# Two-block transformer on one core: the order of loads, roundings and first products at launch

**Profiler page.** One profiled execution on the slowest core, in us unless ns is written; L12 is line 12 of the kernel. 1 busy time (PEld: TensorE's weight loads), 2 busy tenths in 40 slices (PEclk: granted clock), 3 DMA queues, 4 the chain that ended last, 5 costly groups with the idle time before them and its releaser, 6 DMA issues.

```text
span 1031.0 us, 14573 instructions
## 1 busy us (share of the span) xinstructions
PE 969.9 (94%) x5806; PEld 753.1 (73%) x5806; DVE 635.1 (62%) x1248; ACT 378.1 (37%) x589; POOL 70.4 (7%) x111
## 2 busy tenths in 40 slices
PE   4999999999999999999999999999888999999963
PEld 4868889999999868889999997966777354444321
DVE  5898679888865798679898846553566601111102
ACT  5323634343523333634443435444814131111101
POOL 0202000000000002000100001000641000000000
PEclk9999999999999999999999999999999999999987
DMA  9622375766553623386877564222078889999992
GB/s 362 269 97 110 136 316 213 286 233 255 178 221 127 241 83 128 125 360 260 351 292 318 195 260 149 82 83 81 1 322 372 351 343 382 421 421 404 411 422 108
DMA packets 30151, 251.87 MB, mean 244 GB/s; under 512 B 3856, under 2 KB 3984, under 8 KB 5648
## 3 DMA queue, kind: packets, MB, share of 16 engines
q1 hardware_dynamic: 30096, 251.14, 61.3%
HBM read 250.08 MB, written 1.05 MB: 244 GB/s over the span
## 4 chain that ended last, share of the span: by engine, by line
PE 86%; DMA 5%; DVE 3%; ACT 3%; issue 1%; POOL 1%; SPq 0%; DVEq 0%; POOLq 0%
PE bank L728 18%; PE bank L730 17%; PE bank L729 17%; PE bank L1342 10%; PE bank L719 9%; PE bank L1358 5%; DMA m<-in_experts 4%; PE bank L1313 1%; DMA m<-in_w_in 1%; PE bank L1295 1%; PE bank L748 1%; PE bank L1104 1%; PE bank L736 1%; ACT m L1670 1%; DVE w_l L1848 0%
## 5 line engine op out<-in xcount | busy, mean ns | idle before, releaser
L728 PE MATMUL bank<-h_h,fw_h 128*128 128x256 f32 x704 | 195.2, 277 | 2.2 <-issue 2.2
L730 PE MATMUL bank<-h_h,fw_l 128*128 128x256 f32 x704 | 195.0, 277 | 0.0
L729 PE MATMUL bank<-h_l,fw_h 128*128 128x256 f32 x704 | 194.9, 277 | 0.0
L2065 DVE TENSOR_TENSOR fw_l<-blocks_w,fw_h 128x1024 fp32r<-128x1024 f32 x132 | 156.2, 1218 | 3.1 <-ACT fw_h L1537 3.1
L728 PEld LDWEIGHTS bank<-h_h,fw_h 128*128 128x128 f32 x704 | 132.2, 188 | 4.7 <-issue 3.0
L729 PEld LDWEIGHTS bank<-h_l,fw_h 128*128 128x128 f32 x704 | 132.3, 188 | 1.7
L730 PEld LDWEIGHTS bank<-h_h,fw_l 128*128 128x128 f32 x704 | 132.3, 188 | 0.0
L1537 ACT ACTIVATE fw_h<-blocks_w 128x1024 fp32r<-128x1024 f32 x132 | 129.7, 1050 | 4.3 <-DMA blocks_w<-in_ffn 4.3
L1560 ACT ACTIVATE acts<-bank 128x256 f32<-128x256 f32 x44 | 16.9, 385 | 200.9 <-PE bank L730 200.9
L2108 DVE SCALAR_TENSOR_TENSOR m<-m,scratch 128x512 f32<-128x512 f32 x128 | 90.1, 745 | 0.0
L1342 PE MATMUL bank<-m,scratch 128*64 128x512 f32 (+2 forms) x272 | 80.0, 625 | 8.3 <-DMA blocks_w<-in_experts 6.4
(11 more groups left out here) (402 smaller groups left out, 1808.1 us busy)
## 6 DMA issues: line engine op xcount, KB each, us to landing
m<-in_experts SPq DMA_DIRECT2D x51, 1024.0 KB, 11.2
blocks_w<-in_ffn SPq DMA_DIRECT2D x22, 2048.0 KB, 7.7
blocks_w<-in_experts SPq DMA_DIRECT2D x42, 1024.0 KB, 10.0
m<-in_w_ada SPq DMA_DIRECT2D x24, 1024.0 KB, 8.1
m<-in_w_in SPq DMA_DIRECT2D x11, 2048.0 KB, 9.4
blocks_w<-in_ffn SPq DMA_DIRECT2D x22, 1024.0 KB, 4.9
m<-in_w_out SPq DMA_DIRECT2D x6, 2048.0 KB, 7.4
blocks_w<-in_w_in SPq DMA_DIRECT2D x2, 2048.0 KB, 20.2
```

Source lines behind the costliest of these rows:

```text
L728: pe.matmul(out_, xh, wh, start=first and i == 0, stop=False, skip_group_check=True)
L729: pe.matmul(out_, xh, wl, start=False, stop=False, skip_group_check=True)
L730: ins = pe.matmul(out_, xl, wh, start=False, stop=last and i == n - 1, skip_group_check=True)
L2065: dve.tensor_tensor(fw_l[:, slot, at], blocks_w[:, slot, at], f32(fw_h[:, 1 - slot, at]), ALU.subtract)\
```

**Starting point.**

| what | value |
|---|---|
| median of 3 runs | 1034.55 us (1030.39 to 1034.56) |
| the profiled execution | 1032.75 us, span 1031.0 us |
| TensorE busy | 969.9 us (94% of the span) |
| VectorE busy | 635.1 us (62%) |
| ScalarE busy | 378.1 us (37%) |
| chain that ended last | PE 86%, DMA 5%, DVE 3%, ACT 3% |

**Reference program.**

```python
def hybrid_layer(x, g_mix, w_in, ..., w_out, g_ffn, w_gate, w_up, w_down):
    h = rmsnorm(x, g_mix)
    z = h @ w_in
    (a_b, a_c, a_h, g_u, g_v, q, k, v, q_idx, k_idx, w_idx, d_a, d_g) = jnp.split(z, cuts, axis=-1)
    y_a = short_conv_mixer(a_b, a_c, a_h, w_conv_a)
    y_b = gmlp_mixer(g_u, g_v, gmlp_ln_g, gmlp_ln_b, w_s, b_s)
    y_c = dsa_mixer(q, k, v, q_idx, k_idx, w_idx)
    y_d = conformer_conv_mixer(d_a, d_g, w_conf, b_conf, conf_ln_g, conf_ln_b)
    x = x + jnp.concatenate([y_a, y_b, y_c, y_d], axis=-1) @ w_out
    hf = rmsnorm(x, g_ffn)
    return x + (jax.nn.silu(hf @ w_gate) * (hf @ w_up)) @ w_down

def first_block(x, ...):
    for l in range(DEPTH):          # DEPTH = 2
        x = hybrid_layer(x, ...)
    return rmsnorm(x, g_final)

def reference(...):
    x = first_block(x, ...)
    return second_block(x, ...)     # modulation, mLSTM and Fourier mixer, 16 experts
```

**Modification.** The constants come in two transfers: the identity and the rotary tables (columns up to `K_CC`) at the place of the old one, and the rest behind the `qk` weights. Each tile of `x` has a semaphore of its own. The `kwi` weights are issued behind `dadg`. ScalarE rounds the four pieces of the rows before the quarters of `dadg`, and VectorE takes their low parts in that order too. In the first layer `dg` and `da` are computed together, quarter by quarter of the weights' rows, by `split_by_pieces`. TensorE first makes ten products of a zeroed tile that nothing reads. Waits for the constants are moved to where each part is first read.

```diff
--- before.py
+++ after.py
@@ -506,7 +506,8 @@
         filled = [sem(f"filled{n}") for n in range(8)]
         drained = [sem(f"drained{n}") for n in range(8)]
         dve_step, pool_step, passed = sem("dve_step"), sem("pool_step"), sem("passed")
-        const_in, x_in, prm2_in = sem("const_in"), sem("x_in"), sem("prm2_in")
+        ident_in, tables_in, prm2_in = sem("ident_in"), sem("tables_in"), sem("prm2_in")
+        x_in, warm_ready = [sem(f"x{t}_in") for t in range(NT)], sem("warm_ready")
         prm_in, rows_ws_in, kwi_in, ab_in = sem("prm_in"), sem("rows_ws_in"), sem("kwi_in"), sem("ab_in")
         ah_in = sem("ah_in")
         m_in = [sem(f"m{n}_in") for n in range(4)]
@@ -556,8 +557,8 @@
         @block.sync
         def _(sp):
             for t in range(NT):
-                sp.dma_start(x[:, t, :], a["x"][t * P:(t + 1) * P, :]).then_inc(x_in, 16)
-            sp.dma_start(const[:, :], a["const"]).then_inc(const_in, 16)
+                sp.dma_start(x[:, t, :], a["x"][t * P:(t + 1) * P, :]).then_inc(x_in[t], 16)
+            sp.dma_start(const[:, 0:K_CC], a["const"][:, 0:K_CC]).then_inc(ident_in, 16)
             for l in range(DEPTH):
                 res = layer_results(l)
 
@@ -580,14 +581,15 @@
                                          a["w_ada"][4 + b // 2 * 2 + j, :, half]).then_inc(ada_in[b % 2], 16)
 
                 sp.dma_start(prm[:, :], a["prm"][l]).then_inc(prm_in, 16)
-                sp.dma_start(kwi_w[:, :, :].rearrange("p k n -> p (k n)"), w_in("kwi")).then_inc(kwi_in, 16)
                 if l == 0:
                     sp.dma_start(m[:, 2, :], w_in("dadg")).then_inc(m_in[2], 16)
-                else:
+                sp.dma_start(kwi_w[:, :, :].rearrange("p k n -> p (k n)"), w_in("kwi")).then_inc(kwi_in, 16)
+                if l:
                     sp.wait_ge(ada_step, ADA_STEPS * l)
                 sp.dma_start(m[:, 0, :], w_in("vqi")).then_inc(m_in[0], 16)
                 if l == 0:
                     sp.dma_start(m[:, 1, :], w_in("qk")).then_inc(m_in[1], 16)
+                    sp.dma_start(const[:, K_CC:], a["const"][:, K_CC:]).then_inc(tables_in, 16)
                 sp.dma_start(lnrow.rearrange("p r n -> p (r n)"), a["gmlp_ln"][l].partition_broadcast(P)).then_inc(rows_ws_in, 16)
                 sp.dma_start(wsT.rearrange("p h n -> p (h n)"), a["w_s"][l]).then_inc(rows_ws_in, 16)
                 if l == 0:
@@ -750,7 +752,10 @@
                 if len(which) and which[-1] == (31 if l == 0 else 15):
                     mod.done(ins, "mod")
 
-            pe.wait_ge(const_in, 16)
+            pe.wait_ge(warm_ready, 1)
+            for _ in range(10):
+                pe.matmul(bank[7][:, 0:T], hT[:, 0, 0:P], hT[:, 0, :], start=True, stop=True)
+            pe.wait_ge(ident_in, 16)
             for l in range(DEPTH):
                 res = layer_results(l)
 
@@ -763,6 +768,7 @@
                         if l and name == "tx1":
                             modulation_sums(l - 1, range(12 + 4 * t, 16 + 4 * t))
                         if name == "tx2":
+                            pe.wait_ge(tables_in, 16)
                             res.room(pe, "tx2_11")
                             unread(bank[7], (3, 2)[t])
                         pe.wait_ge(xn_ready, ready + t)
@@ -819,6 +825,23 @@
                         ins = chain(to(job)[:, g * T:(g + 1) * T], [(wk[:, k, at], hT[:, k, :]) for k in range(KD)])
                     res.done(ins, job)
 
+                def split_by_pieces(jobs, high, low, ready):
+
+                    wh, wl = split_view(high, low)
+                    for job, _ in jobs:
+                        res.room(pe, job)
+                    for g in range(2):
+                        for sub in range(4):
+                            if g == 0:
+                                pe.wait_ge(in_lo, ready + sub + 1)
+                            for job, c0 in jobs:
+                                at = slice(c0 + g * P, c0 + (g + 1) * P)
+                                ins = split_chain(to(job)[:, g * T:(g + 1) * T],
+                                                  [((wh[:, k, at], wl[:, k, at]), (h1_h[:, k, :], h1_l[:, k, :]))
+                                                   for k in (2 * sub, 2 * sub + 1)], sub == 0, sub == 3)
+                                if (g, sub) == (1, 3):
+                                    res.done(ins, job)
+
                 def split_features(job, high, low, c0):
                     wh, wl = split_view(high, low)
                     res.room(pe, job)
@@ -829,9 +852,12 @@
                     res.done(ins, job)
 
                 pe.wait_ge(h1_ready, 4 * l + 4)
-                pe.wait_ge(in_lo, IN_SUBS * l + DADG + 4)
-                split_features("dg", w_l[:, 3, :], w_l[:, 2, :], T)
-                split_features("da", w_l[:, 3, :], w_l[:, 2, :], 0)
+                if l == 0:
+                    split_by_pieces((("dg", T), ("da", 0)), w_l[:, 3, :], w_l[:, 2, :], DADG)
+                else:
+                    pe.wait_ge(in_lo, IN_SUBS * l + DADG + 4)
+                    split_features("dg", w_l[:, 3, :], w_l[:, 2, :], T)
+                    split_features("da", w_l[:, 3, :], w_l[:, 2, :], 0)
                 pe.wait_ge(in_lo, IN_SUBS * l + VQI + 4)
                 for t in range(NT):
                     split_tokens("vqi", vqi_h[:, :], w_l[:, 0, :], t)
@@ -1428,7 +1454,6 @@
                     act.activation(high[:, at], m[:, s, at], ACT.Copy).then_inc(w2_hi, 1)
 
             act.wait_ge(half_ready, 1)
-            act.wait_ge(x_in, 16 * NT)
             for l in range(DEPTH):
                 res = layer_results(l)
 
@@ -1452,16 +1477,18 @@
                         act.activation(dst[:, at], src[:, at], ACT.Copy).then_inc(in_hi, 1)
 
 
-                squares(lambda t: act.wait_ge(drained[2 * t + 1], l * LAY.count[2 * t + 1] + 1))
                 if l == 0:
-                    act.wait_ge(m_in[2], 16)
-                    rounded_in(w_l[:, 3, :], m[:, 2, :], range(4))
+                    squares(lambda t: act.wait_ge(x_in[t], 16))
+                else:
+                    squares(lambda t: act.wait_ge(drained[2 * t + 1], l * LAY.count[2 * t + 1] + 1))
                 for n in range(4):
                     t, b = n // 2, n % 2
                     part = (slice(None), slice(4 * b, 4 * b + 4), slice(t * P, (t + 1) * P))
                     res.arrived(act, f"tx1_{t}{b}")
                     act.activation(h1_h[part], hT[part], ACT.Copy).then_inc(h1_rounded, 1)
                 if l == 0:
+                    act.wait_ge(m_in[2], 16)
+                    rounded_in(w_l[:, 3, :], m[:, 2, :], range(4))
                     act.wait_ge(m_in[0], 16)
                     rounded_in(vqi_h, m[:, 0, :], range(4))
                 act.wait_ge(m_in[1], 32 * l + 16)
@@ -1798,7 +1825,7 @@
         @block.vector
         def _(dve):
             dve.memset(half[:, :], -0.5).then_inc(half_ready, 1)
-            dve.wait_ge(const_in, 16)
+            dve.memset(hT[:, 0, :], 0.0).then_inc(warm_ready, 1)
 
             def rest_of_columns(s, high, subs=range(4)):
 
@@ -1816,9 +1843,12 @@
                 dve.tensor_copy(modc[:, 2 * l, :, rows], got[:, 0])
                 job.moved(dve.scalar_tensor_tensor(modc[:, 2 * l + 1, :, rows], got[:, 1], 1.0, gain, ALU.add, ALU.mult), "mod")
 
+            dve.wait_ge(ident_in, 16)
             for l in range(DEPTH):
                 res = layer_results(l)
                 S = Steps(dve, dve_step, l * DVE_STEPS)
+                if l:
+                    dve.wait_ge(tables_in, 16)
 
                 def to(job):
                     return bank[LAY.at[job][0]]
@@ -1863,11 +1893,10 @@
                 dve.wait_ge(prm_in, 16 * l + 16)
                 for n in range(4):
                     gained_piece("tx1", C_GMIX, hT, n)
-                if l == 0:
-                    rest_of_dadg(0)
                 for n in range(4):
                     rest_of_h1(n)
                 if l == 0:
+                    rest_of_dadg(0)
                     rest_of_vqi(0)
                 else:
                     modulation(0)
@@ -2544,7 +2573,6 @@
                 pool.sem_inc(drained[n], 1)
             pool.sem_inc(block_used[1], 1)
             pool.wait_ge(half_ready, 1)
-            pool.wait_ge(const_in, 16)
 
             def root(S, dst, src, n, scale, eps, ready):
 
```

**Forecast.** The launch was taken as bound by serial preparation, not arithmetic: the first split job moves from 23.5 us to near 18.3 (17.2 to 19.3), a gain of 5.2 us, less little. Predicted 1029.2 us, range 1025.5 to 1032.5.

**After the run.** Faster: a run takes 0.61% less time than it did.

| | before | after |
|---|---|---|
| median | 1034.07 us (1030.39 to 1034.56, 6 runs) | 1025.8 us (1024.21 to 1027.71, 6 runs) |
| ratio after to before | | 0.9939, 95% interval 0.9923 to 0.9955 |
| span of the profiled execution | 1031.0 us | 1023.9 us |

The ratio is worth 6.3 us (4.7 to 8.0), the two profiled spans differ by 7.1 and the two medians by 8.3; the gain is told by the ratio from here on, as it comes with an interval. The forecast was 1029.2 us, a gain of 5.2 (which off the 1034.55 us then measured would be 1029.35): the direction holds and the time lies inside the range, at its fast edge. The forecast gain lies inside the interval of the timed one.

The account below looks back on a forecast made before the run.

Parts of the forecast that it names:

- The bound: At launch, VectorE's serial preparation holds the first split job until about 23.5 us; shifting that start should reach the end.
- The wait for the constants: Launch on GpSimd: without holding until 9.66 us, normalized rows come about 1.7 us sooner, transposed rows complete near 13.8, not 15.8.
- The first quarter: Launch on VectorE: rows finished near 16 us, then the first low quarter of the weights, 1.16 us, near 17.2.
- The `kwi` products: Launch on TensorE: 5.83 us from 13.5 ends at 19.3; at the pace of later transposes 4.4 us, ending at 17.9.
- The zeros: Launch on TensorE: products of zeros might bring the `kwi` products to later transposes' pace, 4.4 us against 5.83.
- The sigmoid of `dg`: `dg` ends together with `da`, so its sigmoid delays the convolution by one or two microseconds, which VectorE can mostly hide.
- The way it might have ended slower: Late sigmoid puts VectorE's convolution on the path in both later stages and zeros delay transposes: about 1037 us; slower 0.04.

**Why the prediction was right, and which of its steps missed.**

The main cause is the start of the first split product. It moved from 23.51 to 16.63 us in the traces, and TensorE, busy from there on (647 of the next 655 us), handed the 6.88 us on: 6.88 us at the end of `qk`, 6.83 us at the `w_out` transfers of the second block, more than 600 us later; the timed gain is 6.3 us (4.7 to 8.0). The 6.88 us are of one pair of executions: in another kernel with the queue of before the weights reached ScalarE 1.2 us sooner, and in others with the changed queue the `kwi` products began up to 0.9 us later, so by these executions up to about 2 us of it can be chance. No part that was tried brings it by itself. The start waits for the later of two things: the rows and the first quarter of the weights on VectorE, and the `kwi` products on TensorE (those that multiply the small `kwi` weights, ahead of the split products). Rounding the rows first and working by quarters brings the first down to 16.1 us; earlier rows and faster `kwi` products bring the second to 16.8. With the old rounding order in the changed kernel the start was 20.97 us, without quarters 19.70; with the new order and quarters alone in the kernel before the `kwi` products still held it until 20.65.

Point by point:

- **The bound.** The prediction put the launch on VectorE's serial preparation and said that a shift of the start would reach the end. The end of `qk` and the `w_out` transfers, 6.88 and 6.83 us sooner for a start 6.88 us sooner, bear it out.
- **The wait for the constants.** It put the normalized rows 1.7 us sooner and the finished transposed rows at 13.8 us; 1.7 off the 15.8 of before gives 14.1, and it gave no reason for the other 0.3. They were done at 12.60, 3.2 us sooner. The missing part is a semaphore for each tile of the input (ScalarE began at 4.61 us instead of 5.55; at 4.4 to 5.0 in all five kernels with these semaphores, at 5.5 to 5.9 in the three without) and transposes that took 2.24 us instead of 3.65. This step was mis-sized.
- **The first quarter.** VectorE's first low quarter of the weights was forecast near 17.2 us and measured at 16.1, by the same missing microsecond.
- **The `kwi` products.** This is the term that failed most: 5.83 us, or 4.4 with the zeros, against a measured 3.76. The 4.4 were priced from eight transposes that took 1.09 us, as if 32 instructions of another kind ran at their pace. The forecast start of these products, 13.5 us, lay ahead of the prediction's own 13.8 for the rows that they read; they began at 13.07 because the rows were early too. With the landing of the `kwi` weights at 12.83 (forecast 13.4) the start of the split products fell to 16.63 us, below the forecast span of 17.2 to 19.3. Part of that is luck: the same queue released these products at 13.65 and 14.01 us in two other executions. In the trace the start is 1.7 us earlier than the forecast 18.3, and that is what lies between the forecast gain of 5.2 and the 6.9 of the trace; by the times no shortfall is shown, as 5.2 lies within 4.7 to 8.0.
- **The zeros.** The prediction credited them with the faster products. Without them, in the changed kernel, the `kwi` products took the same 3.76 us; only the transposes were slow, and the start was 0.5 us later. Added alone to the kernel before they did shorten these products, from 5.83 to 3.76 us. By the times their worth in the changed kernel stays open (0.17%, with intervals of 0.15% to either side of both ratios), and alone in the kernel before they cost 2.2 us (0.1 to 4.1). Why the products turned fast by 13.6 us in the execution without zeros, and not before about 20 in the kernel before, these runs don't settle.
- **The sigmoid of `dg`.** The prediction let it delay the convolution by one or two microseconds behind VectorE's slack, because `dg` now ends together with `da`. The convolution's input was formed at 31.25 us against 35.18, so VectorE gained 3.9 us where TensorE gained 6.9: the delay was 3.0 us. Its cause was another: TensorE was through with both jobs at 28.0 us, and the sigmoid ran only at 30.52, behind ScalarE's rounding of the `qk` weights until 27.3 us and two table loads. The end didn't feel it: with whole jobs in place of quarters the time rose by the 3.0 us of the later start and nothing came back.
- **The way it might have ended slower.** The prediction priced a convolution put on the path together with transposes delayed by the zeros, at about 1037 us and without a sum. Neither happened: the zeros ended at 7.9 us, the transposes began at 9.12, and the convolution's input came 3.9 us sooner than before.

The two paces of TensorE at launch show in stretches of its work on `kwi`, here of the kernel before and of the changed one (length, busy time and instructions, granted clock, DMA share, GB/s):

```profile
18.00:20.00 2.00, 2.00 (x12) 1.00 1.00 426
```

```profile
14.00:16.00 2.00, 2.00 (x20) 1.00 0.97 418
```

The transposes ahead of them in the kernel before:

```profile
11.45 3.65 PE L774 MATMUL bank<-const,scratch 128*128 128x128 f32 x16 [11.45 <-DVE scratch L1832]
```

The recorded clock is 1.00 (2.4 GHz) in both, but the same products run at 12 and at 20 in two microseconds. With all constants in one transfer the changed kernel ran 11 of them in two microseconds at a recorded 0.50 (1.2 GHz), close to the 12: the slower pace looks like the half clock, although no record shows it. The Trainium skill, "TensorE: Matmul & The Clock Gate", in the section "Part 1: The HAM clock gate", says that the slow clock is the default and that activity releases it, and warns that the recorded clock events can't be fully trusted. By that rule, the traces agree: 3.65 us for the transposes of a TensorE that had done nothing, 2.24 after the zeros, both at a recorded 1.00.

A fall of the clock, on the other hand, is on record. In the changed kernel TensorE waits 1.20 and 1.71 us between its groups of work and the clock stays at 1.00. With the constants whole it waited 2.88 us and the clock fell to 0.50, with the weights rounded first 3.56 us, with the zeros added to the kernel before 4.15 us; without quarters it waited 2.61 us and then 1.93 and the clock did not fall. The three falls cost 1.5 to 2.2 us each. The same page of the Trainium skill, section "HAM oscillation — how this bites in real kernels", tells of a kernel that goes back to the slow clock while it waits for a transfer and starts its next products slow. The longest wait here agrees with it: the clock fell at 20.4 us, inside the wait, and the products that followed ran at half. In the other two the clock fell only 1.1 and 1.4 us after the products had resumed. Of the three waits only that of 2.88 us was for a transfer, the others were for VectorE.

**What to carry to other kernels.**

Where one product needs two prepared operands, prepare the one that arrives first in full, then the other in the order in which the product eats it, and start on the first piece; then look at what stands ahead of it on the same engine, because where two waits end within a few microseconds of each other, cutting only one of them gives little: about 2 us by the trace for the new order and quarters alone, of the 6.9 of all parts. Early work that only wakes TensorE brought the start half a microsecond forward where the real work followed soon, which the times don't resolve, and cost 2.2 us (0.1 to 4.1) where a wait of 4.15 us followed. To judge a change of a few microseconds in a kernel of a millisecond, follow one mark of the trace from stage to stage; it told kernels apart whose timed intervals overlap. Allow about a microsecond for what a launch moves from one execution to the next.

**What the runs showed of the hardware.**

- The granted clock on record can miss a slow pace of TensorE at launch: 12 products of one kind in two microseconds in the kernel before and 20 in the changed one, both at a granted 1.00, and 11 at a granted 0.50 with all constants in one transfer.
- After a wait the clock can stay at half well into the work that follows: in the kernel before with zeros it was at 0.50 from 20.4 to 27.2 us, although the products resumed at 22.31.
- With the same queue of transfers, the `dadg` weights reached ScalarE at 14.12 us in one execution and 15.33 in another, and with the changed queue the `kwi` weights released their products between 13.07 and 14.01: a launch moves by about a microsecond from one execution to the next.
